# Where the residual additions of the first token half are issued: VectorE instead of GpSimd

## The chip, the cores and the metric

One core of a Trainium2 chip runs the whole program. The metric is the device time of one execution in microseconds (us). Engines are called as the profile calls them: PE is TensorE (matmuls; PEld its weight loads), DVE is VectorE, ACT is ScalarE, POOL is GpSimd, SP is SyncE, which issues most DMAs.

## What is computed

One inference step of a four-layer decoder trunk in float32, on 512 prompt tokens and 8 x 4 sample tokens, with 1024 features. Each layer has a token mixer (gated linear attention in layers 0 and 3, forgetting attention with paged keys in layer 1, a convolution module in layer 2) and a SwiGLU block. Around each of these eight blocks stands the same frame, and the change lies in it:

```python
for i in range(DEPTH):                       # 4 layers
    h = rmsnorm(x, norm_g[i, 0])
    m = mixer(h)                             # GLA, FoX, conv, GLA
    x = x + rmsnorm(m, norm_g[i, 1])
    x = x + rmsnorm(swiglu_ffn(rmsnorm(x, norm_g[i, 2]), w1[i], w3[i], w2[i]), norm_g[i, 3])

def rmsnorm(x, g):
    return x * rsqrt(mean(x * x, -1) + 1e-6) * g
```

## The kernel before

Activations lie transposed in SBUF: features on the 128 partitions, in `KD` = 8 tiles `k`, and the 544 tokens (512 + 32) along the free dimension. `HALVES` cuts the tokens into two halves of 272 columns. `xT` is the running x, `yT` holds a block's raw output, `h_hi` or `i_hi` and `h_lo` the two parts into which the next block's input is split, since a matmul is made of three rounded products (high x high, low x high, high x low). Weights come through `ring`, ACT makes their high part (`high`, line 2394), DVE their low part (`low`, line 1632, 128x1024).

Every engine runs a program of its own, written out by hand; semaphores join them. A boundary between two blocks is this:

- PE ends the old block half by half (line 864), then sums the squares over the partitions (`column_sums`, line 842) and spreads the reciprocal root (`spread_half`, line 852) into PSUM banks 4 and 5.
- DVE's `post` (lines 1635 to 1671) adds the last squares (line 1730), makes the reciprocals (1641, 1657), and scales: `z_half(h, tiles)` makes `yT[k] = yT[k] * g[k] * spread` (line 1648), each with one count on `z_done`. All eight tiles of the first half come ahead of the second half. `between` puts pieces of the next block's work inside: `low(0)`, then `low(1)` and the first four `lows` of the first half, then its other four.
- POOL waits on `z_done` for tile after tile and adds: `xT[k] = xT[k] + yT[k]` (line 812), sixteen times a boundary, with a count on `x_done`.
- ACT's `stage_start` (lines 2426 to 2456) waits on `x_done` for each tile and casts the scaled x to `hi` (line 2437); beside the second half's casts it makes the squares of the first half (2440), then those of the second half in one piece (2441).
- DVE's `lows` (line 1680) wait for ACT's casts (`hhi_done`) and make `h_lo` = x g - hi (scalar_tensor_tensor, two SBUF inputs, 128x272), counting `h_done`. When all sixteen are done, DVE adds the squares up in three steps (line 1708).
- PE's `stage_start` starts the new block at once with the raw scaled x: two tiles of output, first half, each k behind its `h_done` (line 887, 24 matmuls an output tile and half), then the second half. Then comes `norm_total` (line 993), which needs DVE's sum of squares, and the rest of the block (line 832).

The first stage start has no boundary ahead of it; seven boundaries lead into a further block. Behind the last block only `post` runs; there `between` is empty, and PE transposes x for the output (line 1601) when `x_done` has reached its last count.

Of the kernel before, what the change touches and what calls it, by code (L numbers as in the profile page):

```python
# [9 lines left out]
ALU = mybir.AluOpType  # L10
# [38 lines left out]
def build(nc, T_in, T_out, depth=4):  # L49
# [5 lines left out]
    (y_prompt, y_sample, gla_sp, gla_ss, fox_kp, fox_vp, fox_lp, fox_ks, fox_vs, fox_ls, cv_p, cv_s) = T_out  # L55

    _, SEQ, D = x_prompt.shape
    DB, DS, _ = x_sample.shape
    DEPTH = norm_g.shape[0]
# [3 lines left out]
    KD = D // P  # L63
# [21 lines left out]
    def sem(name):  # L85
        return ctx.enter_context(nc.semaphore(name))

    with ctx:
# [3 lines left out]
        def placed(name, shape):  # L92

            where = at_sb[0]
            at_sb[0] += 4 * int(np.prod(shape[1:]))
            return sb(name, shape), where

        xT, _ = placed("xT", [P, KD, TOK])
        hT, hT_at = placed("hT", [P, KD, TOK])
        yT, yT_at = placed("yT", [P, KD, TOK])  # L100
# [52 lines left out]
        HALVES = (slice(0, HALF), slice(HALF, TOK))  # L153
# [231 lines left out]
        z_done = sem("z_done")  # L385
        x_done = sem("x_done")
# [92 lines left out]
        def gcol(layer, which, k):  # L479
            return vcol("norm", (layer * 4 + which) * KD + k)  # L480
# [223 lines left out]
        def _(pool):  # L704
# [58 lines left out]
            n_post = [0]  # L763
            for n in range(2 * depth):
# [12 lines left out]
                if n == 2:  # L777
# [14 lines left out]
                    def prepare(b):  # L792

                        for q in range(2):
                            pool.tensor_copy(qz[:, :, q, q * 2 * DS:(q + 1) * 2 * DS],
                                             qblk[:, ds(b, 1), q:PAIRS:2, :].rearrange("p a m n -> p (a m) n"))
                        pool.tensor_copy(lfx.rearrange("p g (h i) -> p g h i", i=DS),  # L797
                                         lf[:, ds(b, 1)].rearrange("p a g (h i) -> p (a g) h i", i=1)
                                         .to_broadcast([P, NPAGES, FH, DS])).then_inc(prepared, 1)
# [6 lines left out]
                    with pool.Fori(0, DB - 1) as b:  # L806
                        pool.wait_ge(scores_full, b * 5 + 5)
                        prepare(b + 1)
                for i in range(2 * KD):
                    k, cols = i % KD, HALVES[i // KD]  # L810
                    pool.wait_ge(z_done, 2 * KD * n_post[0] + i + 1)
                    pool.tensor_tensor(xT[:, k, cols], xT[:, k, cols], yT[:, k, cols], ALU.add).then_inc(x_done, 1)  # L812
                n_post[0] += 1


# [800 lines left out]
        def _(dve):  # L1616
            t = Tally()
# [17 lines left out]
            def post(layer, which, squares, between):  # L1635

                dve.wait_ge(last_sq, 2 * t.post + 1)
                add_square(squares, KD - 1, HALVES[0])
                between(0)
                dve.wait_ge(rcol_done, 2 * t.post + 1)  # L1640
                dve.reciprocal(rinv[:, 0:3], rcol[:, 0:3]).then_inc(rstd_done, 1)
                dve.wait_ge(spread_full, 2 * t.post + 1)
                dve.wait_ge(y_done, t.post + 1)

                def z_half(h, tiles):

                    for k in tiles:
                        dve.scalar_tensor_tensor(out=yT[:, k, HALVES[h]], in0=yT[:, k, HALVES[h]],  # L1648
                                                 scalar=gcol(layer, which, k), in1=acc[:, 4 + h, 0:HALF],
                                                 op0=ALU.mult, op1=ALU.mult).then_inc(z_done, 1)  # L1650

                z_half(0, range(2))
                dve.wait_ge(last_sq, 2 * t.post + 2)
                add_square(squares, KD - 1, HALVES[1])
                z_half(0, range(2, 6))
                dve.wait_ge(rcol_done, 2 * t.post + 2)
                dve.reciprocal(rinv[:, 3:6], rcol[:, 3:6]).then_inc(rstd_done, 1)
                z_half(0, range(6, KD))
                between(1)
                dve.wait_ge(spread_full, 2 * t.post + 2)  # L1660
                t.out[6] += 1
                dve.wait_ge(acc_out[6], t.out[6])
                z_half(1, range(2))
                between(2)
                z_half(1, range(2, KD))
                t.z += 2 * KD
                dve.wait_ge(z_done, t.z)
                dve.nop().then_inc(acc_out[4], 1)
                t.out[4] += 1
                t.post += 1  # L1670

            def stage_start(layer, which, hi, done=None):
# [21 lines left out]
                if done:  # L1694
                    post(*done, between)
                else:
                    for n in range(3):
                        between(n)
# [25 lines left out]
            def add_square(squares, k, cols=slice(0, TOK)):  # L1724

                if k == 1:
                    dve.tensor_tensor(rstd[:], squares[:, 0, :], squares[:, 1, :], ALU.add).then_inc(sum_done, 1)
                else:
                    dve.wait_ge(sum_done, t.sum)
                    dve.tensor_tensor(rstd[:, cols], rstd[:, cols], squares[:, k, cols], ALU.add).then_inc(sum_done, 1)  # L1730
                t.sum += 1
# [1219 lines left out]
```

## Time and profile before

| | us |
|---|---|
| median of 3 runs | 3280.67 |
| lowest and highest run | 3279.50, 3286.32 |
| span of the profiled execution | 3283.3 |
| PE busy | 3108.0 (95%) |
| DVE busy | 1454.4 (44%) |
| ACT busy | 1089.4 (33%) |
| POOL busy | 174.6 (5%), of which 110.6 in the 128 additions of line 812 |

The page gives no time around the span of the profiled execution, so its span is its own time here. Busy time says how long an engine works, not whether anybody waits for it; that is read from the chain of waits, which is followed back from the last instruction, and from the order of time of each engine in one boundary. A row of an order of time gives start, length and the number of like instructions that follow each other; the length of such a group reaches from the first start to the last end, and instructions may overlap their successor on the same engine.

### The profile page before, as it was taken

The numbers are of one execution on the slowest core, as the hardware profiler recorded it, in microseconds if no ns is written. First come the engines' busy times: TensorE is split into PE (matmuls) and PEld (weight loads), VectorE is DVE, ScalarE is ACT, GpSimd is POOL, SyncE is SP. The second block draws the span as 40 slices with busy tenths as digits, with TensorE's granted clock in tenths as the row PEclk, the third lists the DMA queues.
The fourth block names the chain that finished last, engine by engine and source line by source line (L and its number), as shares of the span: only waits on it lengthen the run. The fifth ranks groups of instructions, "written<-read, shape, count | busy, mean of one in ns | idle before, by whom it ended". The sixth has DMA issues, their size and how long they took to land.

```text
span 3283.3 us, 63238 instructions
## 1 busy us (share of the span) xinstructions
PE 3108.0 (95%) x26547; PEld 2866.0 (87%) x26547; DVE 1454.4 (44%) x2121; ACT 1089.4 (33%) x1630; POOL 174.6 (5%) x274
## 2 busy tenths in 40 slices
PE   7998999999999999889999989899999999899998
PEld 7888999999966666689999884789999888899998
DVE  3546444333451211254442499664432454644422
ACT  3433222232275444442222341532222343322222
POOL 1001000014000000010000100010000100100001
PEclk9998999999989999899999999999999999999999
DMA  4133233323215999722333220222332213333331
GB/s 115 58 103 109 85 89 96 90 67 78 77 68 201 376 388 392 289 69 85 89 98 89 64 64 13 59 71 84 89 99 83 65 58 103 111 89 89 95 93 46
DMA packets 472464, 368.11 MB, mean 112 GB/s; under 512 B 24745, under 2 KB 436830, under 8 KB 472316
## 3 DMA queue, kind: packets, MB, share of 16 engines
q1 hardware_dynamic: 459248, 349.25, 33.1%
q10 hardware_dynamic: 11020, 16.22, 1.4%
q8 instruction: 111, 1.82, 0.2%
q0 software_dynamic: 2048, 0.53, 0.2%
q14 instruction: 37, 0.30, 0.0%
HBM read 348.68 MB, written 17.26 MB: 111 GB/s over the span
## 4 chain that ended last, share of the span: by engine, by line
PE 81%; DVE 11%; ACT 5%; issue 2%; POOL 2%; DMA 0%; SPq 0%; ACTq 0%; POOLq 0%; DVEq 0%
PE acc L832 62%; PE acc L1382 3%; DVE big L2287 3%; PE acc L1351 2%; PE acc L1423 2%; PE acc L864 2%; DVE h_lo L1680 1%; POOL xT L812 1%; ACT mix L2767 1%; DVE wsp L1632 1%; DVE yT L1648 1%; PE acc L943 1%; DVE big L1708 1%; PE acc L1366 1%; PE acc L1404 1%
## 5 line engine op out<-in xcount | busy, mean ns | idle before, releaser
L1632 DVE TENSOR_TENSOR wsp<-ring,wsp 128x1024 fp32r<-128x1024 f32 (+1 forms) x360 | 467.4, 1300 | 1098.9 <-ACT wsp L2394 1098.7
L832 PE MATMUL acc<-h_hi,wsp 128*128 128x272 f32 x5376 | 896.7, 289 | 3.2 <-ACT rstd L2451 3.2
L832 PE MATMUL acc<-h_lo,wsp 128*128 128x272 f32 x4320 | 897.3, 289 | 0.0
L2394 ACT ACTIVATE wsp<-ring 128x1024 fp32r<-128x1024 f32 (+1 forms) x360 | 401.8, 1117 | 1378.3 <-PE acc L832 1305.2
L832 PEld LDWEIGHTS acc<-h_hi,wsp 128*128 128x128 f32 x5376 | 758.0, 189 | 3.5 <-issue 3.5
L832 PEld LDWEIGHTS acc<-h_lo,wsp 128*128 128x128 f32 x4320 | 685.9, 190 | 0.0
L832 PE MATMUL acc<-i_hi,wsp 128*128 128x272 f32 x2560 | 439.6, 293 | 21.1 <-DVE wsp L1632 13.4
L832 PE MATMUL acc<-g_hi,wsp 128*128 128x272 f32 x2640 | 439.5, 288 | 0.0
L832 PEld LDWEIGHTS acc<-i_hi,wsp 128*128 128x128 f32 x2560 | 370.0, 193 | 24.5 <-issue 18.7
L832 PEld LDWEIGHTS acc<-g_hi,wsp 128*128 128x128 f32 x2640 | 371.7, 188 | 0.0
L832 PE MATMUL acc<-g_lo,wsp 128*128 128x272 f32 x1320 | 272.1, 288 | 0.0
L812 POOL TENSOR_TENSOR xT<-xT,yT 128x272 f32<-128x272 f32 x128 | 110.6, 898 | 2353.9 <-DVE yT L1648 2353.9
L832 PEld LDWEIGHTS acc<-g_lo,wsp 128*128 128x128 f32 x1320 | 207.4, 189 | 0.0
L2767 ACT ACTIVATE mix<-acc 128x1024 f32<-128x1024 f32 x128 | 129.2, 1022 | 124.8 <-PE acc L1382 124.8
L832 PE MATMUL acc<-o_hi,wsp 128*128 128x272 f32 x704 | 123.7, 295 | 11.6 <-DVE wsp L1632 7.7
L2066 DVE TENSOR_SCALAR yT<-acc,big 128x128 f32<-128x128 f32 x128 | 35.4, 344 | 222.4 <-PE acc L1404 124.8
L832 PEld LDWEIGHTS acc<-o_hi,wsp 128*128 128x128 f32 x704 | 102.6, 194 | 16.5 <-DVE wsp L1632 8.7
L2287 DVE SCALAR_TENSOR_TENSOR big<-big,vecs 128x512 f32<-128x512 f32 x150 | 112.8, 752 | 5.1
L2620 ACT ACTIVATE sil<-sil 128x544 f32<-128x544 f32 x88 | 57.9, 658 | 167.6 <-DVE sil L1967 167.5
L1382 PE MATMUL acc<-ident,mix 128*128 128x128 f32 x736 | 98.5, 279 | 4.1 <-POOL mix L797 4.0
L1382 PEld LDWEIGHTS acc<-ident,mix 128*128 128x128 f32 x736 | 78.9, 140 | 22.0 <-issue 16.1
L1351 PE MATMUL acc<-mix,big 128*32 128x128 f32 x2048 | 82.5, 279 | 10.8 <-ACT mix L2767 10.8
(407 smaller groups left out, 3242.0 us busy)
## 6 DMA issues: line engine op xcount, KB each, us to landing
ring<-in_ffn_w SPq DMA_DIRECT2D x176, 512.0 KB, 3.9
mix<-in_cache_fox_v SPq DMA_DIRECT2D x96, 512.0 KB, 9.3
mix<-in_cache_fox_k SPq DMA_DIRECT2D x92, 512.0 KB, 8.6
ring<-in_ffn_w SPq DMA_DIRECT2D x64, 704.0 KB, 4.4
big<-in_cache_fox_k SPq DMA_DIRECT2D x32, 512.0 KB, 7.9
big<-in_cache_fox_v SPq DMA_DIRECT2D x32, 512.0 KB, 12.8
ring<-in_conv_w SPq DMA_DIRECT2D x24, 512.0 KB, 3.9
ring<-in_gla_wr SPq DMA_DIRECT2D x16, 512.0 KB, 3.6
```

Of the source, the lines that this page charges most:

```text
L812: pool.tensor_tensor(xT[:, k, cols], xT[:, k, cols], yT[:, k, cols], ALU.add).then_inc(x_done, 1)
L832: last = pe.matmul(acc[:, bank + h, 0:HALF], wsp[:, s, w, k * P:(k + 1) * P], rhs[:, k0 + k, h * HALF:(h + 1) * HALF], start=start and k = ...
L864: last = pe.matmul(acc[:, 6 + h, 0:HALF], wsp[:, s, w, k * P:(k + 1) * P], rhs[:, k0 + k, HALVES[h]], start=start and k == 0 and w == 0 an ...
L1351: last = pe.matmul(acc[32 * j:32 * (j + 1), bank, out_cols], qz[:, j, q, :], rhs(2 * j + q), start=(q == 0), stop=(q == 1 and not more), s ...
L1382: last = pe.transpose(acc[:, bank + m // 4, (m % 4) * P:(m % 4 + 1) * P], keys[:, m * P:(m + 1) * P], ident[:])
L1423: last = pe.matmul(acc[32 * j:32 * (j + 1), 7, 0:256], ptb[:, u % 2, g * P + 32 * j:g * P + 32 * (j + 1)], page(places[s // 8], s % 8)[:, ...
L1632: dve.tensor_tensor(wsp[:, s, 1, 0:tiles * P], ring[:, slot, 0:tiles * P], wsp[:, s, 0, 0:tiles * P], ALU.subtract).then_inc(wlo_done, 1)
L2066: last = dve.tensor_scalar(z[:, g * PAGE:(g + 1) * PAGE], acc[:, 4 + n % 2, (g % 4) * PAGE:(g % 4 + 1) * PAGE], behind[:, ds(b * NPAGES + ...
L2287: ins = dve.scalar_tensor_tensor(out=dst, in0=src, scalar=tap_scale(m, w), in1=dst, op0=ALU.mult, op1=ALU.add)
L2394: act.activation(wsp[:, slot % SPLITS, 0, 0:tiles * P], ring[:, slot, 0:tiles * P], ACT.Copy)\
L2620: act.activation(sil[:, a, :], sil[:, a, :], ACT.Silu).then_inc(silu_made, 1)
L2767: act.activation(kT[:, g % 2].rearrange("p m k -> p (m k)"), acc[:, bank:bank + 2, :].rearrange("p b n -> p (b n)"), ACT.Copy).then_inc(kt ...
```

## The change

The eight additions of the first half leave POOL's program and come into DVE's `post`, one behind each scaling, with one scaling between an addition and the scaling that it waits for. POOL keeps the eight of the second half.

```diff
# POOL
-                for i in range(2 * KD):
-                    k, cols = i % KD, HALVES[i // KD]
-                    pool.wait_ge(z_done, 2 * KD * n_post[0] + i + 1)
-                    pool.tensor_tensor(xT[:, k, cols], xT[:, k, cols], yT[:, k, cols], ALU.add).then_inc(x_done, 1)
+                for k in range(KD):
+                    pool.wait_ge(z_done, 2 * KD * n_post[0] + KD + k + 1)
+                    pool.tensor_tensor(xT[:, k, HALVES[1]], xT[:, k, HALVES[1]], yT[:, k, HALVES[1]], ALU.add)\
+                        .then_inc(x_done, 1)
# DVE, post
+                def x_first(tiles):
+                    for k in tiles:
+                        dve.wait_ge(z_done, t.z + k + 1)
+                        dve.tensor_tensor(xT[:, k, HALVES[0]], xT[:, k, HALVES[0]], yT[:, k, HALVES[0]], ALU.add)\
+                           .then_inc(x_done, 1)
                 z_half(0, range(2))
+                x_first(range(1))
                 dve.wait_ge(last_sq, 2 * t.post + 2)
                 add_square(squares, KD - 1, HALVES[1])
-                z_half(0, range(2, 6))
+                for k in range(2, 6):
+                    z_half(0, range(k, k + 1))
+                    x_first(range(k - 1, k))
                 dve.wait_ge(rcol_done, 2 * t.post + 2)
                 dve.reciprocal(rinv[:, 3:6], rcol[:, 3:6]).then_inc(rstd_done, 1)
-                z_half(0, range(6, KD))
+                for k in range(6, KD):
+                    z_half(0, range(k, k + 1))
+                    x_first(range(k - 1, k))
+                x_first(range(KD - 1, KD))
                 between(1)
```

DVE's program at the first boundary (from the gated linear attention of layer 0 into its FFN), from the first scaling on. Before, the scalings (L1648) stand in groups; L1730 adds the last squares of the second half, L1657 makes its reciprocal, L1632 is `low(1)`, L1680 are the `lows`:

```order
L1648 SCALAR_TENSOR_TENSOR yT<-yT,vecs,acc 128x272 [waits y_done,spread_full]
L1648 SCALAR_TENSOR_TENSOR yT<-yT,vecs,acc 128x272
L1730 TENSOR_TENSOR rstd<-rstd,big 128x272 [waits sum_done,last_sq]
L1648 SCALAR_TENSOR_TENSOR yT<-yT,vecs,acc 128x272 x4
L1657 RECIPROCAL rinv<-rcol 128x3 [waits rcol_done]
L1648 SCALAR_TENSOR_TENSOR yT<-yT,vecs,acc 128x272 x2
L1632 TENSOR_TENSOR wsp<-ring,wsp 128x1024 [waits whi_done]
L1680 SCALAR_TENSOR_TENSOR h_lo<-xT,vecs,h_hi 128x272 [waits hhi_done] x4
L1648 SCALAR_TENSOR_TENSOR yT<-yT,vecs,acc 128x272 [waits acc_out6,spread_full]
```

The same place now, from the fifth scaling to the first of the second half; L1656 is an addition, and lines behind the edit have moved by 10 to 13 (L1667 is the reciprocal, L1693 the `lows`):

```order
L1648 SCALAR_TENSOR_TENSOR yT<-yT,vecs,acc 128x272
L1656 TENSOR_TENSOR xT<-xT,yT 128x272 [waits z_done]
L1648 SCALAR_TENSOR_TENSOR yT<-yT,vecs,acc 128x272
L1656 TENSOR_TENSOR xT<-xT,yT 128x272 [waits z_done]
L1667 RECIPROCAL rinv<-rcol 128x3 [waits rcol_done]
L1648 SCALAR_TENSOR_TENSOR yT<-yT,vecs,acc 128x272
L1656 TENSOR_TENSOR xT<-xT,yT 128x272 [waits z_done]
L1648 SCALAR_TENSOR_TENSOR yT<-yT,vecs,acc 128x272
L1656 TENSOR_TENSOR xT<-xT,yT 128x272 [waits z_done] x2
L1632 TENSOR_TENSOR wsp<-ring,wsp 128x1024 [waits whi_done]
L1693 SCALAR_TENSOR_TENSOR h_lo<-xT,vecs,h_hi 128x272 [waits hhi_done] x4
L1648 SCALAR_TENSOR_TENSOR yT<-yT,vecs,acc 128x272 [waits acc_out6,spread_full]
```

Eight additions stand between the first scaling and `low(1)` where none stood; the last squares now have one addition ahead of them, the second reciprocal five. The rest of DVE's program keeps its order.

POOL's program between the first two boundaries' additions and the third's; L782 prepares the gate weights of layer 1:

```order
 L773 COPY big<-big 128x8x4 x3
-L812 TENSOR_TENSOR xT<-xT,yT 128x272 [waits z_done] x32
+L811 TENSOR_TENSOR xT<-xT,yT 128x272 [waits z_done] x16
 L782 TENSOR_TENSOR mix<-wg_sb,vecs 128x1024 [waits vec_in,x_done]
 L786 UNCONDITIONAL_BRANCH [waits pt_in]
```

Of the 32 additions of two boundaries 16 stay; nothing else on POOL moves.

## Rows read from the trace of the kernel before

**Rows 1.** The page: busy time of the engines, and the chain by engine.

```profile
PE 3108.0 (95%) x26547; PEld 2866.0 (87%) x26547; DVE 1454.4 (44%) x2121; ACT 1089.4 (33%) x1630; POOL 174.6 (5%) x274
...
PE 81%; DVE 11%; ACT 5%; issue 2%; POOL 2%; DMA 0%; SPq 0%; ACTq 0%; POOLq 0%; DVEq 0%
```

**Rows 2.** Chain of waits, boundary 1: start us, length us, what.

```profile
316.68 5.12 POOL xT L812 x6
...
322.66 1.92 ACT big L2441
...
324.60 2.44 DVE big L1708
...
329.17 1.31 PE acc L993 x10
```

**Rows 3.** DVE in order of time, boundary 1: start, length, instructions, idle before.

```profile
300.41 0.44 DVE L1730 TENSOR_TENSOR rstd<-rstd,big 128x272 f32<-128x272 f32 x1 [1.57 <-ACT big L2410]
...
304.22 0.91 DVE L1648 SCALAR_TENSOR_TENSOR yT<-yT,vecs,acc 128x272 f32<-128x272 f32 x2 [1.71 <-PE acc L852]
305.05 0.82 DVE L1730 TENSOR_TENSOR rstd<-rstd,big 128x272 f32<-128x272 f32 x1
305.79 1.71 DVE L1648 SCALAR_TENSOR_TENSOR yT<-yT,vecs,acc 128x272 f32<-128x272 f32 x4
...
308.30 1.43 DVE L1632 TENSOR_TENSOR wsp<-ring,wsp 128x1024 fp32r<-128x1024 f32 x1
309.64 3.25 DVE L1680 SCALAR_TENSOR_TENSOR h_lo<-xT,vecs,h_hi 128x272 fp32r<-128x272 f32 x4
312.82 0.89 DVE L1648 SCALAR_TENSOR_TENSOR yT<-yT,vecs,acc 128x272 f32<-128x272 f32 x2
...
329.03 1.22 DVE L1632 TENSOR_TENSOR wsp<-ring,wsp 128x1024 fp32r<-128x1024 f32 x1
```

**Rows 4.** POOL in order of time, boundary 1.

```profile
304.81 7.37 POOL L812 TENSOR_TENSOR xT<-xT,yT 128x272 f32<-128x272 f32 x8 [172.28 <-DVE yT L1648]
...
316.68 5.11 POOL L812 TENSOR_TENSOR xT<-xT,yT 128x272 f32<-128x272 f32 x6 [1.61 <-DVE yT L1648]
```

**Rows 5.** DVE in order of time while POOL rests: first stage; convolution's norm.

```profile
27.69 4.62 DVE L1680 SCALAR_TENSOR_TENSOR h_lo<-xT,vecs,i_hi 128x272 fp32r<-128x272 f32 x11
...
2081.17 2.90 DVE L2342 TENSOR_TENSOR big<-big,rstd 128x272 f32<-128x272 f32 x8
```

**Rows 6.** DVE in order of time in the first FFN.

```profile
341.87 0.73 DVE L1976 TENSOR_TENSOR sil<-sil,root 128x544 f32<-128x544 f32 x1 [0.68 <-ACT sil L2620]
342.63 0.44 DVE L1980 CAST g_hi<-sil 128x544 fp32r<-128x544 f32 x1
```

**Rows 7.** DVE, then POOL, in order of time behind the last block.

```profile
3259.50 0.91 DVE L1648 SCALAR_TENSOR_TENSOR yT<-yT,vecs,acc 128x272 f32<-128x272 f32 x2 [2.85 <-PE acc L852]
...
3262.69 0.16 DVE L1657 RECIPROCAL rinv<-rcol 128x3 f32<-128x3 f32 x1
...
3264.41 3.36 DVE L1648 SCALAR_TENSOR_TENSOR yT<-yT,vecs,acc 128x272 f32<-128x272 f32 x8 [0.76 <-PE acc L852]
...
3260.08 11.70 POOL L812 TENSOR_TENSOR xT<-xT,yT 128x272 f32<-128x272 f32 x16 [397.62 <-DVE yT L1648]
```

**Rows 8.** Stretches: us, busy PE, PEld, DVE, ACT, POOL, PEclk, DMA share, GB/s.

```profile
309.80:313.20 3.40, 2.42 (x9) 2.12 (x10) 3.40 (x5) 1.57 (x3) 2.38 (x3) 0.50 0.53 153
...
330.20:333.70 3.50, 3.50 (x18) 3.50 (x18) 1.34 (x3) 0.27 (x1) 0.00 (x0) 0.51 0.53 150
```

**Rows 9.** Waits: us in total, times, longest; PE in boundary 1, ACT overall.

```profile
PE acc L993 <- DVE rstd L1708: 1.7, 1, 1.7
...
ACT h_hi L2437 <- POOL xT L812: 20.2, 23, 1.5
```

**Rows 10.** Chain of waits: the first 48 matmuls behind two boundaries' totals.

```profile
330.48 7.63 PE acc L832 x48
...
747.25 6.13 PE acc L832 x48
```

## The prediction

> **What bounds the kernel now.** I read the page first: TensorE (PE) is busy for 95% of the span and carries 81% of the chain that ended last; VectorE (DVE) has 11% of it, GpSimd (POOL) 2% [rows 1]. The chain leaves PE at the boundaries, where one block's result is normed, scaled and added to x before the next block can multiply. So I took the first boundary, at 304 us, and followed the chain through it [rows 2]. It runs over DVE until POOL's row at 316.68 (scalings z, the low weights `low(1)`, the low parts `lows` of the first half, the first scalings of the second half), then over POOL's last six additions, ACT's squares (322.66), DVE's tree of sums (324.60), and returns to PE at 329.17. What the reader is to see: of POOL's sixteen additions only the last six lie on this chain. The first eight run from 304.81 to 312.18 [rows 4] beside a DVE that is never idle.
>
> Then DVE's own order of time [rows 3]. From 304.22 to 312.82 each row begins where the row ahead lets it, with no wait named behind the first. Whatever DVE gets more to do in the first half comes later everywhere behind, unless something else becomes shorter. Seven boundaries look like this (the groups of four `lows` take 3.24 or 3.25 us in all seven, and the first scaling of the second half starts 8.59 to 8.60 us behind the first of the first half, here 304.22 to 312.82 [rows 3]); the eighth, behind the last layer, has no `lows` and is counted apart.
>
> **Added to DVE: eight additions a boundary.** The nearest rows are DVE's eight multiplications of the same shape (two SBUF inputs, 128x272, in place): eight in 2.90 us, the last of them 0.44 long [rows 5, 3], so one starts (2.90 - 0.44) / 7 = 0.35 us behind the other. Eight: **+2.8 us**. Each new addition waits on DVE's own semaphore for a scaling, but one other instruction stands between the two (behind the last scaling too, since the addition of tile 6 stands ahead of that of tile 7). A scaling starts 0.41 behind the one ahead and lasts 0.49 to 0.50 (0.91 for two, 1.71 for four [rows 3]); by 0.82, when the addition's turn comes, it has been finished for 0.3. I take 0.35; the other end is in rival B.
>
> **Removed beside DVE: POOL's eight additions.** They slow DVE where it reads two SBUF tensors, and that ends. (a) The sum of squares takes 0.82 beside POOL and 0.44 alone [rows 3]: -0.38. (b) `low(1)` takes 1.43 beside POOL, 1.22 alone (329.03) [rows 3]: -0.21. (c) The four `lows` run from 309.64 to 312.82, 3.18 us [rows 3]; eleven of them alone take 4.62 [rows 5], so one starts (4.62 - 0.50) / 10 = 0.41 behind the other, four take 1.65: -1.53. The scalings read PSUM and one SBUF tensor and keep 0.41 in both places, so they save nothing. Sum **-2.1 us**. The floor of this saving is (a) alone if (b) and (c) were slow for another reason, the ceiling is the sum; I take the sum, since POOL's additions [rows 4] lie beside the slow rows, and the same instructions are at their short times where POOL rests.
>
> **Net on DVE, and who feels it.** +2.8 - 2.1 = **+0.7 us** at the first scaling of the second half (from 312.82 to 313.5). In between, the first `lows` start 2.8 - 0.6 = 2.2 later (309.64 to 311.9), then run faster. Behind it nothing has changed: POOL's eight additions of the second half, 5.11 us for the last six [rows 4], ACT's squares and DVE's tree follow at their old distances, and the return to PE comes 0.7 later. Seven boundaries: 7 x 0.7 = +4.8.
>
> Three things that the edit moves and that I count at nothing. The second reciprocal stands behind the fifth addition now, 1.4 later (5 x 0.35 - 0.38); PE spreads it, and 1.7 us after its start the second half can begin (3262.69 to 3264.41 in the last boundary [rows 7]): at 310.5, while DVE comes to it only at 313.5; the cover is 3.0 us. The column sums of the second half do not move: one addition (0.35) stands ahead of the sum of squares, which gives 0.38 back. ACT's first-half casts get their tiles at the latest 310.9 instead of 312.2, but `low(1)` still stands ahead of the `lows` that read them. PE's restart comes 2.2 later; its cover is the wait of 1.7 ahead of the total of the squares [rows 9], plus the 0.7 by which that total itself comes later.
>
> **The last boundary.** Here POOL's sixteen additions run without a pause from 3260.08 to 3271.78 [rows 7], and PE's last transposes wait for the last. After: DVE needs 8 x 0.41 + 8 x 0.35 + 0.36 + 0.09 = 6.5 from 3259.50, so the second half's first scaling starts at 3266.0; POOL starts 0.58 behind (as 3260.08 behind 3259.50) and needs 8 x 11.70 / 16 = 5.85, to 3272.5. **+0.7 us.**
>
> **Sum.** 4.8 + 0.7 = +5.5 us, on the profiled span of 3283.3. That span lies 2.6 us above the median of the three runs, 3280.67; the page gives no time around the span. As a difference it is put on the median: 3280.7 + 5.5 = **3286.2 us**, 0.17% slower. One thing spreads it: the first 48 matmuls behind a boundary take 7.63 us in some and 6.13 in others [rows 10], three long and four short ones in this execution, the long one here at a granted clock of 0.51 (1.2 of 2.4 GHz) from 330.2 to 333.7 [rows 8]. Which ones those are is not tied to the change; from none to all seven it is -4.5 to +6 us.
>
> **The rivals.**
>
> A, the forecast: +5.5, with -3 to +5 around it from the clock and the run.
>
> B, slower: the additions do not overlap the scalings. For it: in the FFN's chain, where each DVE instruction waits for the one directly ahead, the next starts 0.76 behind one of 0.73 [rows 6], so nothing overlaps. If an addition started only when the scaling directly ahead had ended (0.50 + 0.03 instead of 0.41), each would cost 0.12 more: 8 x 0.12 = 0.95 a boundary in all eight, +5.5 + 7.6 = 13, **3294**. It decides from about 0.02 us an addition (8 x 8 x 0.02 = 1.2), since the forecast stands just under the bound below. Against it: the instruction waited for is one further ahead. The Trainium skill ("VectorE: DVE Perf Modes", The DRAIN you can't avoid) has the next Vector operation start only when the pipeline of the one ahead is empty; by that, an addition costs its full 0.44, 8 x 0.09 = 0.7 more a boundary, +11 in all, 3292. The trace disagrees: scalings of 0.49 start 0.41 apart [rows 3].
>
> C, slower: PE becomes the bound. It restarts 2.2 later at half clock (granted 0.50 at 309.8 to 313.2 [rows 8]). A longer low stretch costs a busy PE half its length; up to 3.4 us more of it are hidden by the wait of 1.7 [rows 9], so the 2.2 are covered. With 7 us more, 3.5 - 1.7 = 1.8 in each of seven, 12.6 on top of 5.5: +18, **3299**. Against it: once restarted, PE gets its first four tiles 0.41 apart instead of 0.92 and is fuller than before.
>
> D, faster: POOL's first-half additions set the pace, and DVE is quicker at them. For it: ACT waits 20.2 us for POOL's additions ahead of `h_hi` alone [rows 9], and eight take 7.37 on POOL against 2.8 on DVE. If the boundary shrank by that, 7 x 4.6 = 32: **3249**. The Trainium skill ("GPSIMD Engine Reference", Engine selection) puts elementwise work on VectorE, GpSimd being some two times slower with two inputs; the rows bear that out for the single addition. Against it as a time: the chain touches no first-half addition of POOL at the boundaries that have `lows` [rows 2].
>
> **How the numbers follow.** About 0.2%, 6.6 us, is what a measurement of this kernel can tell from no change. A 0.75 (0.49 within, 0.25 slower, 0.01 faster: its centre stands close to that bound, and a small error in the addition's price carries it over); B 0.14 and C 0.06, both slower; D 0.05, faster. So faster 0.06, same 0.49, slower 0.45. The range: below, A with every clock term in its favour, a little over 6 under it, 3280; above, B with a margin for the clock, 3296. Outside stay D, most of C and A's tails, under 2 in 10.
>
> **What would show it.** In the profile after: line 1656 with eight additions 0.35 behind the row ahead (right) or 0.5 (B); `low(1)` at 1.22 and the four first `lows` at 1.7 together; the second half's first scaling 9.3 us behind the first of the boundary (now 8.6); POOL only from there on; the total of squares on PE 25.6 us behind the boundary's first scaling instead of 24.9, still behind a wait of PE of 1 to 2 us (if that wait is gone: C). Wrong would be a `lows` group that stays at 3.2 with POOL at rest: then the slowing was not POOL's, and each boundary costs 2.2 rather than 0.7.

## The result, and the profile after

| | before | after |
|---|---|---|
| median of 20 runs, us | 3284.66 | 3296.41 |
| lowest and highest run of after, us | | 3288.95, 3302.16 |
| span of the profiled execution, us | 3283.3 | 3294.9 |
| mean granted clock of PE in it | 0.970 | 0.968 |

The ratio is 1.0035 with an interval of 1.0029 to 1.0042: the change makes the kernel 0.35% (11.7 us) slower. One of the 20 runs of the kernel before took 9061.48 us and is no part of the ratio. The forecast was +5.5 us, 3286.2, in a range of 3280 to 3296; the measured time lies 10.2 us above the one and 0.4 above the other.

The page of the kernel after (busy time by engine; the chain by engine) answers to [rows 1]. POOL has lost 58 us of busy time and DVE's has grown by 7; nothing on this page says slower.

```profile
PE 3109.8 (94%) x26547; PEld 2873.1 (87%) x26547; DVE 1461.6 (44%) x2185; ACT 1088.3 (33%) x1630; POOL 116.8 (4%) x210
...
PE 81%; DVE 11%; ACT 5%; issue 1%; POOL 1%; DMA 0%; ACTq 0%; SPq 0%; POOLq 0%; DVEq 0%
```

The order of time of DVE in the first boundary, kernel after (start, length, instructions, idle before), answers to [rows 3]:

```profile
304.58 0.90 DVE L1648 SCALAR_TENSOR_TENSOR yT<-yT,vecs,acc 128x272 f32<-128x272 f32 x2 [1.71 <-PE acc L852]
305.41 0.43 DVE L1656 TENSOR_TENSOR xT<-xT,yT 128x272 f32<-128x272 f32 x1
305.76 0.43 DVE L1743 TENSOR_TENSOR rstd<-rstd,big 128x272 f32<-128x272 f32 x1
...
310.38 0.79 DVE L1656 TENSOR_TENSOR xT<-xT,yT 128x272 f32<-128x272 f32 x2
311.09 1.22 DVE L1632 TENSOR_TENSOR wsp<-ring,wsp 128x1024 fp32r<-128x1024 f32 x1
312.22 1.74 DVE L1693 SCALAR_TENSOR_TENSOR h_lo<-xT,vecs,h_hi 128x272 fp32r<-128x272 f32 x4
313.87 0.90 DVE L1648 SCALAR_TENSOR_TENSOR yT<-yT,vecs,acc 128x272 f32<-128x272 f32 x2
```

An addition holds DVE for 0.35 us (305.41 to 305.76, 310.38 to 311.09 for two); the sum of squares takes 0.43, `low(1)` 1.22, four `lows` 1.65 from start to start (312.22 to 313.87). The second half's first scaling comes 313.87 - 304.58 = 9.29 behind the first of the boundary, +0.70. On POOL, same view and place, the first half has gone [rows 4]; on PE the total of squares stands behind a wait as long as before, 330.26 - 304.58 = 25.68 behind the first scaling, where it was 329.17 - 304.22 = 24.95 [rows 2, 3]:

```profile
314.45 1.69 POOL L811 TENSOR_TENSOR xT<-xT,yT 128x272 f32<-128x272 f32 x2 [181.66 <-DVE yT L1648]
...
330.26 1.94 PE L993 MATMUL acc<-ones,rstd 128*128 128x1 f32 x10 [1.74 <-DVE rstd L1721]
```

Summed over the seven boundaries, the way from first scaling to total is 180.5 us after and 175.0 before: +5.5. The rest of the loss is behind the total. The chain of waits of the kernel after (start, length, what), the 48 matmuls behind each total; L887 is the stage start, which lies on this chain at no boundary but the second:

```profile
332.19 8.56 PE acc L832 x48
...
743.68 6.30 PE acc L887 x36
...
750.98 6.13 PE acc L832 x48
...
1462.59 7.66 PE acc L832 x48
...
1879.46 7.67 PE acc L832 x48
...
2179.73 7.67 PE acc L832 x48
...
2596.58 7.67 PE acc L832 x48
...
2882.37 6.13 PE acc L832 x48
```

The same view of the kernel before, for the five boundaries that [rows 10] leave out:

```profile
1458.16 6.14 PE acc L832 x48
...
1872.80 7.65 PE acc L832 x48
...
2171.96 6.13 PE acc L832 x48
...
2586.56 7.68 PE acc L832 x48
...
2871.12 6.12 PE acc L832 x48
```

The same 48 matmuls take 6.13 or 7.66 us, 1.53 apart. Before, three of the seven are long; after, five, and the first of them twice over: its total's ten small matmuls take 1.94 instead of 1.31 and the 48 take 8.56. That is 6 x 1.53 = 9.2 against 3 x 1.53 = 4.6 us. The stretches of the kernel after (us; busy PE, PEld, DVE, ACT, POOL; PEclk; DMA share; GB/s) show what the long ones are, in the first boundary and in the third:

```profile
330.20:333.70 3.50, 3.44 (x17) 3.45 (x18) 2.31 (x3) 0.27 (x1) 0.00 (x0) 0.57 0.23 64
333.70:337.10 3.40, 3.40 (x17) 3.40 (x16) 0.12 (x1) 0.00 (x0) 0.00 (x0) 0.50 0.84 246
...
1465.40:1468.80 3.40, 3.40 (x22) 3.40 (x22) 0.00 (x0) 0.00 (x0) 0.00 (x0) 0.72 0.64 181
```

PE is full in them. In the first boundary the granted clock is 0.57 and then 0.50, half speed, where the kernel before had 1.00 again from 333.7 on (a low stretch up to there [rows 8]). In the third, 0.72 is a mean: the granted clock is 0.50 up to 1467.3 and 1.00 behind it. Between the two spans lie 11.6 us: 5.5 on the way to the totals, 4.5 behind them (4.6 by these rows), 0.4 in the last boundary; the remaining 1.2 lie in the mixers and ahead of the first boundary.

### The profile page after: what moved, and what is told of

Read it like the earlier page. It is cut to its first block, busy times and chain, and to the rows that moved or that the text cites. A ratio compares the mean times of both kernels' runs of the same rounds, so it can differ in the third digit from the quotient of the medians.

```text
span 3294.9 us, 63238 instructions
## 1 busy us (share of the span) xinstructions
PE 3109.8 (94%) x26547; PEld 2873.1 (87%) x26547; DVE 1461.6 (44%) x2185; ACT 1088.3 (33%) x1630; POOL 116.8 (4%) x210
## 4 chain that ended last, share of the span: by engine, by line
PE 81%; DVE 11%; ACT 5%; issue 1%; POOL 1%; DMA 0%; ACTq 0%; SPq 0%; POOLq 0%; DVEq 0%
PE acc L832 62%; PE acc L1382 3%; DVE big L2300 3%; PE acc L1351 2%; PE acc L1423 2%; PE acc L864 2%; ACT mix L2780 1%; POOL xT L811 1%; DVE wsp L1632 1%; DVE h_lo L1693 1%; DVE yT L1648 1%; PE acc L943 1%; DVE big L1721 1%; PE acc L1366 1%; DVE xT L1656 1%
## 5 line engine op out<-in xcount | busy, mean ns | idle before, releaser
L1632 DVE TENSOR_TENSOR wsp<-ring,wsp 128x1024 fp32r<-128x1024 f32 (+1 forms) x360 | 465.9, 1295 | 1100.3 <-ACT wsp L2407 1100.2
L811 POOL TENSOR_TENSOR xT<-xT,yT 128x272 f32<-128x272 f32 x64 | 53.0, 860 | 2423.0 <-DVE yT L1648 2423.0
L832 PE MATMUL acc<-o_hi,wsp 128*128 128x272 f32 x704 | 123.8, 295 | 11.6 <-DVE wsp L1632 7.7
```

Source lines behind the costliest of these rows:

```text
L811: pool.tensor_tensor(xT[:, k, HALVES[1]], xT[:, k, HALVES[1]], yT[:, k, HALVES[1]], ALU.add)\
L832: last = pe.matmul(acc[:, bank + h, 0:HALF], wsp[:, s, w, k * P:(k + 1) * P], rhs[:, k0 + k, h * HALF:(h + 1) * HALF], start=start and k = ...
L1632: dve.tensor_tensor(wsp[:, s, 1, 0:tiles * P], ring[:, slot, 0:tiles * P], wsp[:, s, 0, 0:tiles * P], ALU.subtract).then_inc(wlo_done, 1)
```

## The experiments

A table first, since each kernel is read by the same three numbers. "To the totals" is the time from a boundary's first scaling to its total, summed over the seven; "long" counts the 48-matmul groups of 7.6 us or more among the seven, a double one (8.5 to 8.8) as two. The runs of one row are compared with the kernel before on the same chip (medians there 3284.95, 3284.16 or 3285.01). The ratio is taken from these runs and is not the quotient of the two medians; the two differ by up to 0.0013 (add_beside, 1.0087 by medians).

| kernel | median us | ratio | to the totals | long |
|---|---|---|---|---|
| before | 3284.66 | | 175.0 | 3 |
| after | 3296.41 | 1.0035 [1.0029, 1.0042] | 180.5 | 6 |
| same_after | 3296.85 | 1.0033 [1.0020, 1.0045] | 180.5 | 7 |
| same_before | 3281.15 | 0.9988 [0.9980, 0.9997] | 174.3 | 2 |
| fill07 | 3288.16 | 1.0011 [1.0002, 1.0021] | 177.4 | 3 |
| fill10 | 3294.90 | 1.0028 [1.0017, 1.0039] | 181.4 | 7 |
| after_warm | 3288.46 | 1.0009 [1.0000, 1.0019] | 180.4 | 0 |
| before_warm | 3289.04 | 1.0006 [0.9997, 1.0015] | 175.5 | 0 |
| before_warm2 | 3290.53 | 1.0018 [1.0009, 1.0026] | 175.1 | 0 |
| pool_rest | 3277.23 | 0.9984 [0.9973, 0.9995] | 159.7 | 6 |
| add_beside | 3313.68 | 1.0100 [1.0083, 1.0118] | 195.9 | 3 |
| second_on_dve | 3277.27 | 0.9980 [0.9971, 0.9988] | 170.9 | 1 |
| second2 | 3282.41 | 0.9995 [0.9986, 1.0003] | 170.9 | 0 |
| second_warm | 3279.99 | 0.9987 [0.9975, 0.9998] | 171.5 | 0 |

Each kernel has one trace. How far one trace can be trusted shows in the stretches from a total to the first scaling of the next boundary. In the four FFN stages such a stretch takes 389.7 us, or 391.2 or 392.8 with one or two steps of 1.53 behind its total, and nothing else, in all fourteen traces. The four together take 1560.2 and 1558.6 in the two traces of the kernel before, 1564.8 in both of the kernel after and in fill10, and 1558.6 to 1558.7 where the wait is filled. The mixers vary by themselves: layer 1's stretch takes 685.98 in one trace of the kernel before and 689.72 in the other, at a mean granted clock of 0.97 and 0.96.

**The two kernels again, unchanged.** Theory: the loss is the change's, +5.5 on the way to the totals and the rest behind them. Rival: the two profiles differ by chance.

> The changed kernel once more, for a second trace of it. In the first trace the path at the seven boundaries was 0.73 us longer each (1.19 in the second one), as the sum had it, 6 us in all, and another 5 us came from the granted clock: the 48 matmuls behind the total of the squares met a low stretch at 6 of 7 boundaries instead of 3, with 1.5 us each. Theory L (the low stretch is luck of one execution): the second trace shows another number of such boundaries, 2 to 6, the path again 0.7 longer, and the ratio to before is near 1.002 once many runs are taken. Theory S (the longer path itself makes the low stretch commoner or places it): again 6 of 7, and the ratio stays at 1.0035.

> The kernel before once more, for a second trace of it: what an unchanged kernel shows. Ratio 1.000 within 0.001. Theory L: the number of boundaries at which the matmuls behind the total of the squares take 7.6 instead of 6.1 us differs from the 3 of 7 of the first trace (2 to 6). Theory S: it is 3 of 7 again, at the same boundaries.

The changed kernel comes to 1.0033, and its trace again has more long groups (7 against 2). So the loss belongs to the change. Chance has a part all the same: the kernel before has two long groups in this trace and three in the first. And an unchanged copy at 0.9988, a little outside the 0.001 that was expected and with an interval that leaves out 1, says that ratios of this kernel are good to 0.1 to 0.15%, not to what their intervals claim.

**A delay without any addition moved.** Kernel before, with 8 (fill07) or 16 (fill10) small reciprocals on DVE ahead of the second half's first scaling, at the seven boundaries; the edit of fill10, without the line that allocates `fill`:

```diff
                 between(1)
+                if t.post < 2 * depth - 1:
+                    for i in range(16):
+                        dve.reciprocal(fill[:, 3 * i:3 * i + 3], epsb[:, 0:1].to_broadcast([P, 3]))
                 dve.wait_ge(spread_full, 2 * t.post + 2)
```

> The kernel before, with eight tiny reciprocals on VectorE (128x3, into a scratch tile) ahead of the first scaling of the second half at each of the seven boundaries that lead into a further block: about 0.7 us of path and nothing else; the additions stay on GpSimd, TensorE restarts when it did before. If the length of the path is all that counts (with whatever the clock makes of it), this costs what the change costs at these boundaries, 1.003 to 1.0035 (+10 to +11 us). If the path alone counts and the clock is luck: 0.7 x 7 = +5 us, 1.0015. If the change's extra time comes from the later restart of TensorE (1.7 us later there, unchanged here): +5 us as well, but then the low stretch behind the total of the squares is met at about 3 of 7 boundaries here and at 6 of 7 in the changed kernel.

> The kernel before, with sixteen tiny reciprocals on VectorE ahead of the first scaling of the second half instead of eight: 1.04 us of path at each of the seven boundaries (eight took 0.52 by the trace of that run), so that TensorE's total of the squares starts about 25.7 us behind the first scaling, where it starts in the changed kernel. Theory C: the boundaries behind the mixers meet the low clock as in the changed kernel: path 7.3 us and three more low stretches, 4.6 us, together +12, ratio near 1.0035. Rival R: the path alone, +7.3 us, 1.002, with the matmuls behind the total at 7.2 us at the boundaries behind layers 1, 2 and 3.

DVE in order of time, then PE's total, then two rows of the chain (the first and the last of the seven boundaries), kernel fill10; lines behind the edit have moved by one to four:

```profile
311.40 1.10 DVE L1663 RECIPROCAL fill<-epsb 128x3 f32<-128x3 f32 x16
312.43 0.87 DVE L1649 SCALAR_TENSOR_TENSOR yT<-yT,vecs,acc 128x272 f32<-128x272 f32 x2
...
328.47 1.28 PE L994 MATMUL acc<-ones,rstd 128*128 128x1 f32 x10 [1.32 <-DVE rstd L1712]
...
329.75 7.66 PE acc L833 x48
...
2879.91 7.67 PE acc L833 x48
```

POOL still does all sixteen additions here; the reciprocals hold DVE for 1.03 (311.40 to 312.43). The way to the totals grows by 6.4, about as in the changed kernel, and all seven groups are long (7.65 to 7.67), four more than before: 6.1 us, of which 4.6 show in the FFN stages. The ratio is 1.0028; its interval holds both the delay alone (7 x 1.03 = 7.2 us, 1.0022) and what theory C expected (1.0035), so it is the trace that decides for C. In fill07 the eight reciprocals took 0.52 and not the 0.7 that was expected: the way grows by 2.4 us, three groups stay long, and the ratio is 1.0011, the delay alone (7 x 0.52 = 3.6 us). So the long groups need no moved addition and no later restart of PE, which stays where it was (6.56 us behind the first scaling); a delay is enough.

**The wait of PE filled.** Behind the stage start PE waits 1.7 us for the total [rows 9]. Eleven matmuls without use (they write a PSUM bank that is overwritten) go into that wait, behind every stage start, in the changed kernel and in the kernel before:

```diff
+            pe.wait_ge(acc_out[4], t.out[4])
+            for _ in range(11):
+                pe.matmul(acc[:, 4, 0:HALF], hi[:, 0, 0:P], hi[:, 1, HALVES[0]], start=True, stop=True)
```

> The changed kernel, with eleven extra matmuls (128x272, their result is overwritten) on TensorE in the wait ahead of the total of the squares, about 1.4 of the 1.9 us that it sits idle there. Theory C (the half of the change's cost that the sum did not have is the low granted clock that the 48 matmuls behind this wait meet, 8.8 us from the total to the spread instead of 7.2): with the wait filled, the stretch from the total to the spread is 7.2 to 7.3 us at all boundaries, 5 to 8 us come back, and the ratio to before falls from 1.0034 to about 1.0015. Rival R (the rest comes from TensorE's later restart or from the additions themselves): the time stays at 1.003 or above, since the path does not change.

> The kernel before, with the same eleven matmuls in the same wait. Theory C: the 2 or 3 boundaries of seven that met the low clock lose it, 3 to 4.6 us, ratio 0.9985 to 0.999; against this kernel the changed one with its wait filled is then 6 us slower, which is the path alone. Rival R: 1.000.

> The kernel before with its wait filled, once more, since the first run of it gave 1.0006 where 0.9985 to 0.999 was expected although the low clock behind the wait was gone at all seven boundaries. If the low clock merely went elsewhere (that trace had it longer inside the mixers' own stages): again 1.000 to 1.001. If the first run was an unlucky one: 0.9985 to 0.9995, as a copy of the kernel before that differs in nothing gave 0.9988 there.

PE in order of time around the first total, then a stretch behind it (columns as above), then rows of the chain (the group behind the first total, a later group of the convolution's stage, the group behind the fifth total), kernel after_warm:

```profile
325.98 1.55 PE L901 MATMUL acc<-h_hi 128*128 128x272 f32 x11
327.87 1.28 PE L996 MATMUL acc<-ones,rstd 128*128 128x1 f32 x10 [0.34 <-DVE rstd L1724]
...
329.00:332.40 3.40, 3.40 (x29) 3.40 (x29) 1.29 (x2) 0.26 (x1) 0.00 (x0) 1.00 0.55 158
...
329.14 6.13 PE acc L832 x48
...
1882.43 6.27 PE acc L832 x48
...
2172.90 6.14 PE acc L832 x48
```

The wait left is 0.3 us, PE goes on at 1.00, all seven groups are short, and the changed kernel loses 8 us of its time (3296.4 to 3288.5; 1.0035 to 1.0009), with DVE's and POOL's programs as they were and the way to the totals at 180.4. That shows what the term is worth in the changed kernel. The same filling in the kernel before makes its groups short too (three of them by 1.53) and should have gained 4 to 5 us; it did not, 1.0006 and 1.0018. The same rows of before_warm's chain say where the time is: elsewhere.

```profile
332.39 6.14 PE acc L832 x48
...
1886.05 6.27 PE acc L832 x48
...
2179.78 6.12 PE acc L832 x48
```

The convolution's stage between the last two rows takes 293.73 us, 290.47 in after_warm (1882.43 to 2172.90) and 289.67 in the kernel before (1882.29 to 2171.96), and the first boundary's group comes at 332.39, 329.14 and 330.48. These two traces are the slowest of before_warm's eleven runs (3293.43) and the fastest of after_warm's (3286.15), so they overstate the difference. The trace of before_warm2 (3289.79, its median being 3290.53) has the time in layer 1's stretch instead: 692.52 at a mean granted clock of 0.95, against 685.98 at 0.97 in the kernel before. Inside the mixers PE has many pauses, and the granted clock falls there in other places in each trace. Whether a later or earlier arrival moves those places systematically, or whether this is each execution's chance, these runs do not settle.

**POOL without the first half.** Kernel before, where POOL adds only one column of each first-half tile at the seven boundaries: the relief of DVE without its price.

```diff
+                    if i < KD and n < 2 * depth - 1:
+                        cols = slice(0, 1)
```

> The kernel before, with GpSimd's eight additions of the first half cut to one of 272 columns at the seven boundaries that lead into a further block (most of the first half's residual is left out); VectorE's program is as before. It shows the second term of the sum alone. Theory: the slowing of the sum of squares, of the low weights and of the first low parts goes, 2.1 us, so the first scaling of the second half starts 6.5 instead of 8.6 us behind the first of the boundary, and the path is 7 x 2.1 = 15 us shorter, ratio 0.9955 give or take 0.0015 of clock. Rival: these were slow for another reason (VectorE waiting for ACT's casts, or the weights landing): 8.2 to 8.6 us, ratio 0.999 to 1.000.

DVE, then POOL, then DVE in order of time, first boundary, kernel pool_rest:

```profile
304.62 0.91 DVE L1650 SCALAR_TENSOR_TENSOR yT<-yT,vecs,acc 128x272 f32<-128x272 f32 x2 [1.71 <-PE acc L854]
...
308.47 1.10 POOL L814 TENSOR_TENSOR xT<-xT,yT 128x1 f32<-128x1 f32 x1 [0.22 <-DVE yT L1650]
...
308.30 1.22 DVE L1634 TENSOR_TENSOR wsp<-ring,wsp 128x1024 fp32r<-128x1024 f32 x1
309.44 1.73 DVE L1682 SCALAR_TENSOR_TENSOR h_lo<-xT,vecs,h_hi 128x272 fp32r<-128x272 f32 x4
311.09 0.90 DVE L1650 SCALAR_TENSOR_TENSOR yT<-yT,vecs,acc 128x272 f32<-128x272 f32 x2
```

The relief is there in full: the second half's first scaling comes 311.09 - 304.62 = 6.47 behind the first, 2.12 less than before, at all seven boundaries, as (a) + (b) + (c) of the prediction have it. The way to the totals is 15.3 us shorter, but the runs are only 5 to 8 us shorter (0.9984; 0.9955 was expected). Here too the total falls elsewhere, and six groups' worth of low clock stand behind it instead of three: -15.3 + 4.6 is about the 10.6 by which its span, 3272.7, lies under the span before. The profiled run (3274.34) is one of its faster ones; where the median, 3277.23, loses another 3 us, no trace shows.

**The additions beside POOL's.** Kernel before, with eight additions of constants into scratch (bytes) on DVE at the places where the changed kernel has its own; POOL keeps its sixteen: the price without the relief.

```diff
...
+                def beside(n):
+                    if t.post < 2 * depth - 1:
+                        for _ in range(n):
+                            dve.wait_ge(fill_done, filled[0])
+                            dve.tensor_tensor(fill[:], reset[:, 0:HALF], reset[:, HALF:TOK], ALU.add)\
+                               .then_inc(fill_done, 1)
+                            filled[0] += 1
...
-                z_half(0, range(2, 6))
+                for k in range(2, 6):
+                    z_half(0, range(k, k + 1))
+                    beside(1)
...
```

> The kernel before, with eight more additions of 128x272 (two SBUF inputs, constants, into a scratch tile) on VectorE in the places of the change, while GpSimd goes on making its own eight. It shows the first term without the second. Theory: an addition costs VectorE 0.35 only when GpSimd rests; beside GpSimd's it takes up to 0.92, and the low parts behind may be quicker for it, since GpSimd is done by then: the first scaling of the second half 12.5 to 15 us behind the first of the boundary (9.3 in the changed kernel, 8.6 before), ratio 1.008 to 1.014. Rival: an addition costs 0.35 wherever it stands: 11.4 us, ratio 1.006.

DVE in order of time, first boundary, kernel add_beside:

```profile
302.51 0.82 DVE L1653 TENSOR_TENSOR fill<-reset 128x272 uint8<-128x272 f32 x1
...
305.34 0.59 DVE L1653 TENSOR_TENSOR fill<-reset 128x272 uint8<-128x272 f32 x1
305.85 0.49 DVE L1660 SCALAR_TENSOR_TENSOR yT<-yT,vecs,acc 128x272 f32<-128x272 f32 x1
...
311.57 1.73 DVE L1698 SCALAR_TENSOR_TENSOR h_lo<-xT,vecs,h_hi 128x272 fp32r<-128x272 f32 x4
```

Beside POOL an addition on DVE takes 0.44 to 0.75, three of the eight 0.51 (305.34 to 305.85), where it takes 0.35 alone, and the scaling between them keeps 0.41. The second half's first scaling is 2.94 later than before, 11.5 behind the first. That is nearer to the rival's 11.4 than to the 12.5 to 15 that were expected, but not for the rival's reason: the eight additions take 4.5 us and not 2.8, and since POOL's have ended at 310.2, the four `lows` from 311.57 on are fast again (1.66 in place of 3.18). The way to the totals grows by 20.9 us and the runs by 28.7; in the trace another 10 lie behind the totals, 6.9 in the mixers of layers 1 to 3 and 3.1 in the FFN stages, and 2.5 are saved ahead of the first boundary. The Trainium skill ("SBUF — State Buffer", Who interferes with whom) says that a Vector instruction with two SBUF inputs contends with a GpSimd instruction that reads SBUF, and that one with at most one SBUF input, outside the two-port modes, does not. The trace agrees, with 0.35 against 0.44 to 0.75 for the one and 0.41 in both cases for the other.

**The mirror.** POOL keeps the first half, DVE adds the second: two additions behind the first two scalings, then one behind each. The last lines of the edit:

```diff
...
-                z_half(1, range(2, KD))
+                z_half(1, range(2, 3))
+                for k in range(3, KD):
+                    z_half(1, range(k, k + 1))
+                    x_second(range(k - 1, k))
+                x_second(range(KD - 1, KD))
```

> The mirrored change: GpSimd keeps the additions of the first half, VectorE makes those of the second half, one behind each scaling. These are the ones that lay on the chain. By the accounting that held for the first half (0.35 us an addition, no slowing of what runs beside): the two additions behind the first scalings +0.7, the four low parts that follow 2.48 to 1.65 us, then six scalings and additions in 4.6 us, so the last addition ends about 1.2 us earlier than GpSimd's did; ACT, with 0.84 us a tile for cast and square, becomes the next bound and leaves 0.5 to 0.9 us a boundary; the last boundary 1.2 us earlier. Sum -5 to -7 us, ratio 0.998, with up to 5 us either way from the clock. Rival: additions on VectorE never pay, whichever half: +5 us or more, 1.0015 and above.

> The mirrored change once more, as the candidate that beats both kernels: 0.998 again if the gain is its path (0.8 us shorter at six boundaries, 4 to 5 us, and 0.5 behind the last block), 0.999 to 1.000 if the first run was a lucky one.

> The mirrored change (second half's additions on VectorE, ratio 0.998), with six extra matmuls in its shorter wait of 0.9 us ahead of the total of the squares. Theory C: its one boundary of seven at the low clock goes, 1.5 us, ratio 0.9975. Rival R: no change, or slower by what the six matmuls take if they end behind the sum of squares (up to 0.3 us a boundary, 2 us).

DVE in order of time, then PE's total, first boundary, kernel second_on_dve:

```profile
311.03 0.78 DVE L1669 TENSOR_TENSOR xT<-xT,yT 128x272 f32<-128x272 f32 x2
...
317.94 3.38 DVE L1694 SCALAR_TENSOR_TENSOR h_lo<-xT,vecs,h_hi 128x272 fp32r<-128x272 f32 x8
321.25 3.74 DVE L1722 TENSOR_TENSOR big<-big 128x2176 f32<-128x2176 f32 x2
...
325.80 1.28 PE L993 MATMUL acc<-ones,rstd 128*128 128x1 f32 x10 [0.31 <-DVE rstd L1722]
```

The second half is where POOL was on the chain (its last six additions [rows 2]); without it the last eight `lows` take 3.38 us in place of the 4.95 that they take beside POOL in the kernel after, and the total comes 325.80 - 301.62 = 24.18 behind the first scaling, 0.77 earlier. The wait of PE shrinks there to 0.3 (to 0.8 in most of the others), and at most one group is long. This order is faster than the changed kernel by 0.4 to 0.55%. Against the kernel before it has 0.9980 and 0.9995, and with six matmuls in its wait 0.9987 (0.9975 was expected): a gain of about 0.1%, no more than the unchanged copy showed. By what was expected of second2, its 0.9995 makes the first run a lucky one. That it beats the kernel before is likely by the chain and not shown by the runs.

## Why the prediction was wrong

**The price of the additions: right.** 0.35 us each, as from [rows 5]; rival B (0.5 each) is out. The Trainium skill ("VectorE: DVE Perf Modes", The DRAIN you can't avoid) says that the next operation does not start until the pipeline is empty, and also that one that is not held starts earlier. The prediction left out the second half of this and so read 0.7 a boundary out of it; the trace shows the earlier start, since the addition at 305.41 comes 0.83 behind two scalings of 0.49 each.

**The relief: right, part by part.** 0.43, 1.22 and 1.65 stood in the forecast as 0.44, 1.22 and 1.65, and pool_rest shows it alone (2.12 of 2.12).

**Net and place: right.** +0.70 at the second half's first scaling and 0.73 at the total in the first boundary. Over seven boundaries 5.5 were measured for 4.8. The surplus is mostly the second boundary: there the 36 matmuls of the stage start ran to the total without a wait (743.68, 6.30 long in the chain above), at a granted clock of 0.50 from 743.7 to 747.1, and the way grew by 1.2. So the cover that PE's restart was counted against held at six boundaries and failed at one, by 0.5 us. This is rival C's mechanism, at a twenty-fifth of its price; and it is in part chance, since the second trace of the kernel before has such a low stretch and no wait there too, and between the second pair of traces this boundary grew by 0.7. At the other six the cover was hardly used. PE restarts 1.7 later, not 2.2 (8.28 us behind the first scaling, before 6.56), since its first low part is itself quicker (in the first boundary PE follows 0.65 behind the start of that part, before 1.14). And in the first boundary its low clock ends 12.4 us behind the first scaling in both kernels (granted 0.50 up to 316.6 before and 317.0 after, then 1.00), so that a later restart has less of it; the wait for the total stays at 1.74.

**The second reciprocal: right.** It is late and hidden. The waits of PE in the first boundary of the kernel after (us in total, times, longest): 2.2 for it where the same line waited 0.7 before, 1.7 for the total as in [rows 9].

```profile
PE acc L852 <- DVE rinv L1667: 2.2, 1, 2.2
PE acc L993 <- DVE rstd L1721: 1.7, 1, 1.7
```

**The last boundary: sign right, size off.** Order of time of DVE, then POOL, kernel after, answering to [rows 7]:

```profile
3270.76 0.91 DVE L1648 SCALAR_TENSOR_TENSOR yT<-yT,vecs,acc 128x272 f32<-128x272 f32 x2 [2.85 <-PE acc L852]
...
3277.26 3.35 DVE L1648 SCALAR_TENSOR_TENSOR yT<-yT,vecs,acc 128x272 f32<-128x272 f32 x8
...
3277.83 5.76 POOL L811 TENSOR_TENSOR xT<-xT,yT 128x272 f32<-128x272 f32 x8 [404.12 <-DVE yT L1648]
```

The second half starts 6.50 behind the first (forecast 6.5), and POOL ends 12.83 behind it, 12.28 before: +0.55, of which 0.35 reach the end of the span (0.56 in the second pair of traces), where 0.7 were forecast.

**The clock behind the total: the step that failed.** "Which ones those are is not tied to the change", says the prediction, and so it gave the long groups a spread around zero, -4.5 to +6. The runs tie them to when the total comes. A total that is 0.7 later behind a like wait met the low clock in five boundaries, one or two of them twice over, instead of in two or three; fill10, with about the same lateness from another source, in all seven; both kernels with the wait filled, in none. The term was +4.6 us in one pair of traces (3 to 6 long) and 5 x 1.53 = 7.6 in the other (2 to 7), as large as everything that had been counted, and with a sign. The runs say the same without the traces: of their 11.7 us, the way and the last boundary explain 5.9. The sign does not follow from the lateness alone: add_beside, 2.9 later, has three long groups, as many as the kernel before, and pool_rest, 2.1 earlier, six. The wait of 1.7 us was read only as cover for a later restart, and not as what stands ahead of a low clock. One thing in the rows pointed there: the low stretch of the first boundary began right behind that wait [rows 8, 9].

The Trainium skill ("TensorE: Matmul & The Clock Gate", HAM oscillation — how this bites in real kernels) advises, where matmuls wait for DMAs, to issue all those of one tile ahead of the wait, so that PE stays warm. Here the wait is for DVE. The rows agree for the groups behind the total (granted 0.50 to 0.57 behind the wait, 1.00 with it filled); for the whole kernel they do not, since before_warm gained nothing.

**The base: a second, smaller error.** The forecast was put on 3280.67, the median of three runs; over 20 runs the kernel before stands at 3284.66, 4.0 us higher. A run's time lies 1.6 us above its span (3296.52 for 3294.9), so the profiled execution itself was a run of about 3284.9. The sum was made from that execution, and put on it would have been 3284.9 + 5.5 = 3290.4. Of the miss of 10.2 us, 4.0 are the base and 6.2 the change.

**What stays open.** Why the kernel before does not gain from a filled wait, while the changed one gains 8 us. With both filled they run alike (3288.5 against 3289.0 and 3290.5), although the changed one's way to the totals is 5 us longer; in these traces its mixers of layers 1 to 3 are 8 to 9 us shorter, but two traces of the unchanged kernel already differ by 4.6 there (1220.1 and 1224.7). And why a given total meets the low clock: behind the mixers of layers 1 to 3 PE waited in the kernel before about as long as elsewhere, and none of the three groups there was long (1458.16, 2171.96, 2871.12); with 0.5 us of delay one of them was, with 1.0 all three.

## What to carry to other kernels

Prices taken from start to start of like instructions, and reliefs from the same instruction where the neighbour engine rests, held to some hundredths of a microsecond. Work moved to another engine pays its price there, and only what it frees counts against that: here 2.8 us for 2.1, since POOL's first half was not on the chain and slowed only its neighbour. The second half was on the chain, and moving it shortened the way to the totals (170.9 against 175.0), though the runs do not show that it beats the kernel before. A wait on TensorE is cover, but matmuls behind it may run at half clock: where a trace shows the same group with two lengths behind a wait, a change that shifts the end of that wait has a term of up to that difference times the number of places, in either direction, which one trace of the kernel before does not tell. For differences under 0.3%, an unchanged copy of the kernel belongs among the runs.

## What the runs showed of the hardware that was not expected

The same 48 matmuls behind the same wait have three lengths, 6.13, 7.66 and, with the ten ahead of them, one more step of 1.53 (8.56 + 1.94 against 6.13 + 1.31), and a shift of 0.7 to 1.0 us in when they start decides between them in many boundaries. Making a boundary shorter can meet the low clock as well: in pool_rest the totals came 2.1 us earlier and six groups' worth were long, against three.

And the slowing between DVE and POOL goes both ways. In pool_rest an addition by POOL of one column takes 0.19 us busy in 42 of 56 cases; beside the sum of squares it takes 0.32, and beside `low(1)` 1.10, in each of the seven boundaries: it starts at 308.47, while DVE's `low(1)` runs from 308.30 to 309.52, and ends at 309.57, 0.05 behind it.
